# Earlier input loads, reordered ScalarE and VectorE work in the delta rule, and reordered block boundaries in a two-block fp32 transformer

**Profiler page.** How to read it: one execution, slowest core, us unless ns; L and a number is a source line. 1 busy time by engine, 2 the same in 40 slices (tenths; PEclk the granted TensorE clock), 3 DMA queues, 4 the chain that set the end, 5 groups by cost and what they waited for, 6 DMA issues and landing times.

```text
span 1247.8 us, 23366 instructions
## 1 busy us (share of the span) xinstructions
PE 1194.3 (96%) x8148; PEld 1078.2 (86%) x8148; DVE 714.5 (57%) x1513; ACT 705.1 (57%) x1319; POOL 879.8 (71%) x371
## 2 busy tenths in 40 slices
PE   8999899898999999999999999799999999999996
PEld 6988898777999998888999998778788887999996
DVE  4657667465766667446666666167344634444444
ACT  7667677455565556656655555565366445444442
POOL 5836643257888886726888896888778465988882
PEclk9999999999999999999999999899999999999999
DMA  7687522235866665524566664566556344666650
GB/s 274 198 162 168 157 90 85 69 105 166 241 197 188 191 194 166 170 67 128 168 194 189 194 199 143 168 187 186 168 165 223 102 131 139 187 187 192 182 162 34
DMA packets 61064, 203.27 MB, mean 163 GB/s; under 512 B 6320, under 2 KB 12720, under 8 KB 60864
## 3 DMA queue, kind: packets, MB, share of 16 engines
q1 hardware_dynamic: 53280, 192.96, 50.8%
q10 hardware_dynamic: 7712, 9.32, 3.7%
HBM read 198.07 MB, written 4.19 MB: 162 GB/s over the span
## 4 chain that ended last, share of the span: by engine, by line
PE 33%; issue 32%; POOL 31%; DVE 2%; DMA 1%; ACT 0%; POOLq 0%; SPq 0%; DVEq 0%; ACTq 0%
POOL wlo L167 31%; PE bank L180 8%; PE bank L181 8%; PE bank L182 8%; PE solve L182 2%; PE solve L181 2%; PE solve L180 2%; DMA raw<-in_stream 1%; PE bank L1718 0%; PE bank L1719 0%; DVE resid L2139 0%; POOL scr L2302 0%; DVE scr L2134 0%; PE bank L1644 0%; PE bank L1635 0%
## 5 line engine op out<-in xcount | busy, mean ns | idle before, releaser
L167 POOL TENSOR_TENSOR wlo<-raw,whi 128x1024 fp32r<-128x1024 f32 x363 | 874.7, 2435 | 345.5 <-ACT whi L163 343.9
L163 ACT ACTIVATE whi<-raw 128x1024 fp32r<-128x1024 f32 x364 | 381.1, 1055 | 138.1 <-PE bank L182 124.5
L180 PE MATMUL bank<-xhi,whi 128*128 128x256 f32 x936 | 271.3, 290 | 7.7 <-POOL wlo L167 4.0
L181 PE MATMUL bank<-xlo,whi 128*128 128x256 f32 x936 | 265.9, 284 | 0.0
L182 PE MATMUL bank<-xhi,wlo 128*128 128x256 f32 x936 | 265.7, 284 | 0.0
L180 PEld LDWEIGHTS bank<-xhi,whi 128*128 128x128 f32 x936 | 180.4, 193 | 11.2 <-POOL wlo L167 4.3
L180 PE MATMUL bank<-whi,xhi 128*128 128x512 f32 (+2 forms) x456 | 180.7, 396 | 8.1 <-issue 4.4
L181 PEld LDWEIGHTS bank<-xlo,whi 128*128 128x128 f32 x936 | 180.5, 193 | 1.2
L182 PEld LDWEIGHTS bank<-xhi,wlo 128*128 128x128 f32 x936 | 180.3, 193 | 0.0
L181 PE MATMUL bank<-wlo,xhi 128*128 128x512 f32 (+2 forms) x456 | 175.9, 386 | 0.0
L182 PE MATMUL bank<-whi,xlo 128*128 128x512 f32 (+2 forms) x456 | 175.8, 386 | 0.0
(11 more groups left out here) (414 smaller groups left out, 1729.8 us busy)
## 6 DMA issues: line engine op xcount, KB each, us to landing
raw<-in_stream SPq DMA_DIRECT2D x364, 512.0 KB, 3.7
band_scratch<-band ACTq DMA_DIRECT2D x1, 3072.0 KB, 35.2
area<-band_scratch ACTq DMA_DIRECT2D x2, 1024.0 KB, 8.9
resid<-in_x SPq DMA_DIRECT2D x2, 512.0 KB, 6.4
scr<-in_row_b_gate ACTq DMA_DIRECT2D x1, 1024.0 KB, 4.6
out<-resid SPq DMA_DIRECT2D x4, 256.0 KB, 2.0
tab<-in_tabs ACTq DMA_DIRECT2D x1, 640.0 KB, 10.7
area<-in_row_final ACTq DMA_DIRECT2D x1, 512.0 KB, 5.5
```

Source lines behind the costliest of these rows:

```text
L163: act.activation(whi[:, n.s, :], raw[:, n.s, :], ACT.Copy).then_inc(hi_ready, 1)
L167: pool.tensor_tensor(wlo[:, n.s, :], raw[:, n.s, :], whi[:, n.s, :].bitcast(F32), ALU.subtract).then_inc(lo_ready, 1)
L180: nc.tensor.matmul(out_ap, a_hi, b_hi, start=start, stop=False)
L181: nc.tensor.matmul(out_ap, a_hi, b_lo, start=False, stop=False)
```

**Old kernel.**

| what | value |
|---|---|
| median time, 3 runs | 1250.04 us (1249.17 to 1252.81) |
| profiled execution: its own time, its span | 1249.66 us, 1247.8 us |
| TensorE matmul busy | 1194.3 us (96%) |
| GpSimd (POOL) busy | 879.8 us (71%) |
| VectorE (DVE) busy, ScalarE (ACT) busy | 714.5 us (57%), 705.1 us (57%) |
| mean DMA rate over the span | 163 GB/s |
| granted TensorE clock, whole span | 0.99 |
| granted TensorE clock, 790 to 800 us and 280 to 290 us | 0.71, 0.86 |

**Reference program.**

```python
# first_block
h = x + gated_deltanet(rmsnorm(x))          # proj 1024 -> 6176, conv of width 4, delta rule in chunks of 64, gate silu(z), w_out 2048 -> 1024
h = h + conv_gated_mlp(rmsnorm(h))          # up 1024 -> 2 x 2816, conv of width 3, silu(gate) * val, down 2816 -> 1024
h = h + sliding_window_sink_attention(...)  # shared k and v, 16 heads of 64, window 128
h = h + conv_gated_mlp(rmsnorm(h))
x = rmsnorm(h)                              # final_norm_w
# second_block
h = rms_norm(x, pre_mix_norm)
proj = h @ w_in                             # GLA q, k, v, g, a and MLA c_q, c_kv, k_pe
y_a = gla_branch(...) @ w_o_gla
y_b = mla_branch(...) @ w_o_mla
g_a, g_b = split(sigmoid(h @ w_gate + b_gate))
x = x + rms_norm((g_a * y_a + g_b * y_b) @ w_out, post_mix_norm)
f = (silu(h2 @ w_ffn_gate) * (h2 @ w_ffn_up)) @ w_ffn_down   # h2 = rms_norm(x, pre_ffn_norm)
out = x + rms_norm(f, post_ffn_norm)

# delta rule, per head and chunk of 64 tokens
t_mat = inverse(I + strict_lower(k_beta @ k.T * decay))
v_new = t_mat @ v_beta - (t_mat @ (k_beta * exp(gc))) @ state
o     = (q * exp(gc)) @ state + (q @ k.T * decay) @ v_new
state = state * exp(gc_last) + (k * exp(gc_last - gc)).T @ v_new
```

**Change tried.**

- First microseconds: the rows of x are loaded ahead of the weights, the first unit is loaded without its padding (32 columns in place of 128 per block of rows), constants are loaded between later units, the transposes go to eight banks, and the first block of the query and key projection starts on half a unit. VectorE takes two of the four squares.
- Delta rule: ScalarE's pass of squares comes ahead of the decays, with an exponential issued early; the last gate (`silu_z(3)`) comes later; two of the four spread copies move to VectorE (`last_spreads`); the copy of `second_values` and VectorE's last tile copy come earlier in their steps; the scratch of the last three output roots (`root_out`, pairs 5 to 7) is PSUM and no longer the SBUF tile `root_tmp`.
- Borders: `raw_act` rounds the next units between its squares and splits; at the border of the two blocks GpSimd's weighting of the residual stands one unit earlier in its stream, three refills precede the root, and the rescaling of the residual comes after `chunk(1)`.
- Last FFN tiles: `up(20)` precedes `down(17)`, with the stream's order of units to match.

```diff
             square_of(2)
+            if key != "ffn2":
+                refill(act, last - 1)
+            if beside:
+                beside()
             for k in (4, 5):
                 hi_of(act, key, 0, k)
             square_of(3)
             for k in (6, 7):
                 hi_of(act, key, 0, k)
+            refill(act, last)
         def copy_root(act, key, bank):
             act.wait_ge(RS.bcast, RAW[key] + 1)
...
             up(19, 0)
+            up(20, 0)
             down(17, 0)
-            up(20, 0)
             up(21, 0)
             down(18, 0)
...
                 if b == 3:
                     pe.wait_ge(GT.copied, 1)
                 if b >= 4:
                     pe.wait_ge(CV.conv, b - 3)
-                weights_still(pe, unit(BASE["qk"] + b), [proj_bank(b)[:, 0:SEQ]], KD, 0)
+                if b == 0:
+                    n = unit(BASE["qk"])
+                    pe.wait_ge(FIRST.lo, 1)
+                    for k in range(KD):
+                        if k == 4:
+                            pe.wait_ge(lo_ready, n.u + 1)
+                        w = slice(k * P, k * P + P)
+                        mm = three(proj_bank(0)[:, 0:SEQ], whi[:, n.s, w], wlo[:, n.s, w], xhi[:, k, :], xlo[:, k, :],
...
                     act.activation(MD[own, ms, :], MU[own, ms, own], ACT.Copy).then_inc(DN.d_made, 1)
+            sum_squares(act, 13)
+            act.activation(root_tmp[:, 2:3], root_tmp[:, 0:1], ACT.Exp)
             decays(0)
-            sum_squares(act, 13)
             for i, src in ((EGC, GC), (DEC, DEC)):
...
                 if u % 4 == 3:
                     silu_z(u // 4)
-            for u in range(12, 16):
+            for u in (12, 13, 14):
                 refill(act, BASE["z"] + u)
-            silu_z(3)
             act.wait_ge(DN.solved, 1)
             act.activation(TN[32:64, :, 32:64], TN[32:64, :, 0:32], ACT.Copy).then_inc(DN.spread, 1)
+            act.wait_ge(unit_done, BASE["z"] + 16)
+            silu_z(3, (1, 0))
             act.wait_ge(DN.solved, 2)
-            for b in range(4):
+            for b in (1, 3):
                 own = slice(32 * b, 32 * b + 32)
                 act.activation(MU[own, :, own], UD[own], ACT.Copy).then_inc(DN.spread, 1)
...
+            for b in (0, 2):
+                own = slice(32 * b, 32 * b + 32)
+                dve.wait_ge(DN.solved, 2)
+                dve.tensor_copy(MU[own, :, own], UD[own]).then_inc(DN.unfolded, 1)
...
                 if i == 2:
                     pe.wait_ge(DN.tile_copied, 7 * q + 2)
-                    pe.wait_ge(DN.spread, 5)
...
+                if g > 5:
+                    pe.wait_ge(DN.rooted, g)
...
                 if i == 0:
-                    act.wait_ge(DN.spread, 5)
+                    act.wait_ge(DN.spread, 3)
                     for own in (slice(32, 64), slice(96, 128)):
                         act.activation(PM[own, 0:256], ps[0][own, 0:256], ACT.Copy).then_inc(DN.tile_copied, 1)
                 else:
+                    act.wait_ge(DN.unfolded, 2)
                     act.activation(PM[64:128, :], ps[0][64:128, :], ACT.Copy).then_inc(DN.tile_copied, 1)
...
                 c = n // 2
+                g = pair_at(n, 11)
+                if g is not None:
+                    second_values(g)
                 if n % 2 and n < 32:
                     conv_first(act, 16 + c)
-                for lag, stage in ((8, first_values), (16, split), (9, state), (10, query_states), (13, squares_of),
-                                   (11, second_values), (6, copy_v)):
+                if n == 1:
+                    refill(act, BASE["z"] + 15)
+                for lag, stage in ((8, first_values), (16, split), (9, state), (10, query_states), (13, squares_of), (6, copy_v)):
                     g = pair_at(n, lag)
+                    if n == 33 and stage is squares_of:
+                        copy_v(7)
                     if g is not None and (g, stage) != (7, copy_v):
                         stage(g)
-                if n == 33:
-                    copy_v(7)
                 q, i = tile_at(n)
                 if i in (0, 5):
...
             def root_out(g):
-                pad = ps[1] if g < 5 else root_tmp
+                pad = ps[1] if g < 5 else ps[4][:, SEQ:512]
                 w, tmp = (pad[:, 4 * i:4 * i + 4].rearrange("p (t r) -> p t r", t=NT) for i in range(2))
                 dve.wait_ge(DN.squares, 4 * g + 4)
                 if g < 5:
                     dve.wait_ge(CV.conv, 2 * g + 23)
+                elif g < 7:
+                    dve.wait_ge(DN.vn1, 2 * g + 4)
+                else:
+                    dve.wait_ge(DN.vn2, 8)
                 for t in range(NT):
...
                     conv_scaled(dve, 16 + n // 2)
+                if n == 1:
+                    last_spreads(dve)
+                q, i = tile_at(n)
+                if i == 7:
+                    tile_copy(q, i)
                 for lag, stage in ((12, second_out), (10, rest_of_values), (14, root_out), (15, gate), (16, split)):
                     g = pair_at(n, lag)
                     if g is not None:
                         stage(g)
-                q, i = tile_at(n)
-                if i in (2, 7):
+                if i == 2:
                     tile_copy(q, i)
                 if n % 2 and n < 32:
...
-            raw_act(act, "mix", "final", junk)
-            refill(act, BASE["cq"] - 2)
-            refill(act, BASE["cq"] - 1)
-            act.dma_start(W_A2[0:16, :], w_a2).then_inc(MX.w_a2, 16)
-            for n, (t, h, cols) in enumerate(BANKS):
+            def weighted_square(n):
+                t, h, cols = BANKS[n]
                 act.wait_ge(RS.weighted, n + 1)
                 square(act, "mix", n, scr[:, t, cols], junk2[:, t, cols])
+
+            raw_act(act, "mix", "final", BASE["cq"] - 1, junk, lambda: weighted_square(0))
+            for n in (1, 2, 3):
+                weighted_square(n)
+            act.dma_start(W_A2[0:16, :], w_a2).then_inc(MX.w_a2, 16)
             r = root_of("mix")
+            for k in range(3):
+                refill(act, BASE["cq"] + k)
             act.wait_ge(RS.root, RAW["mix"] + 1)
-            for t, h, cols in BANKS:
-                act.activation(resid[:, t, cols], scr[:, t, cols], ACT.Copy,
-                               scale=root_of("final")[:, t:t + 1]).then_inc(rescaled, 1)
-            act.wait_ge(rescaled, 4)
-            act.dma_start(scr[:].rearrange("p t c -> p (t c)"),
-                          rows["b_gate"].broadcast_to([P, 2 * D])).then_inc(MX.row_gate, 16)
             for name, n, dst, b0, width in (("cq", 4, CQ, 0, QL), ("ckv", 2, CKV, 2, KVL)):
-                for k in range(n - 1):
-                    refill(act, BASE[name] + k)
+                if name == "ckv":
+                    refill(act, BASE[name])
                 for t in range(NT):
                     copy(BASE[name] + n - 1, dst[:, t, :], ps[b0 + t][:, 0:width], scale=r[:, t:t + 1])
...
             chunk(1)
+            for t, h, cols in BANKS:
+                act.activation(resid[:, t, cols], scr[:, t, cols], ACT.Copy,
+                               scale=root_of("final")[:, t:t + 1]).then_inc(rescaled, 1)
+            act.wait_ge(rescaled, 4)
+            act.dma_start(scr[:].rearrange("p t c -> p (t c)"),
...
-        def load_x(sp):
+        H0, H1 = slice(0, 512), slice(512, D)
+
+        def load_start(sp):
             sp.dma_start(resid[:, 0, :], x[0:P, :]).then_inc(IN.x0, 16)
-            sp.dma_start(resid[:, 1, :], x[P:SEQ, :]).then_inc(IN.x1, 16)
+            sp.dma_start(resid[:, 1, H0], x[P:SEQ, H0]).then_inc(IN.x1, 16)
+            sp.dma_start(raw[:, 0, 0:BA], stream[0][:, 0:BA]).then_inc(landed[0], 16)
+            sp.dma_start(resid[:, 1, H1], x[P:SEQ, H1]).then_inc(IN.x1_rest, 16)
+            load_unit(sp, unit(1))
...
+            act.activation(whi[:, 0, 0:BA], raw[:, 0, 0:BA], ACT.Copy).then_inc(hi_ready, 1)
+            act.wait_ge(IN.a_norm, 16)
+            for k in range(KD):
+                act.wait_ge(TR.turned, k + 1)
+                act.activation(xhi[:, k, :], ps[k][:, 0:SEQ], ACT.Copy, scale=first_col[:, k:k + 1]).then_inc(TR.hi, 1)
+            act.wait_ge(landed[1], 16)
+            act.activation(whi[:, 1, H0], raw[:, 1, H0], ACT.Copy).then_inc(FIRST.hi, 1)
+            act.activation(whi[:, 1, H1], raw[:, 1, H1], ACT.Copy).then_inc(hi_ready, 1)
             round_unit(act, unit(2))
             act.wait_ge(IN.x1, 16)
-            squares_of_token_tile(1)
+            square(act, "a", 1, resid[:, 1, H0], scr[:, 1, H0])
+            act.wait_ge(IN.x1_rest, 16)
+            square(act, "a", 3, resid[:, 1, H1], scr[:, 1, H1])
...
+            dve.tensor_tensor(wlo[:, 0, 0:BA], raw[:, 0, 0:BA], whi[:, 0, 0:BA].bitcast(F32), ALU.subtract).then_inc(lo_ready, 1)
+            dve.wait_ge(IN.x0, 16)
+            for n, cols_ in ((0, H0), (2, H1)):
```

(100 more changed lines are left out.)

64 lines of the change are left out of this document (25 added, 39 removed).

**Effect.** Faster: a run takes 3.2% less time than it did.

The kernel after the change takes 1210.39 us (median; 1210.32 to 1210.57) against 1249.61 us for the kernel before in the same comparison: 39.2 us less, a ratio of 0.9682 with a 95% interval of 0.9664 to 0.9700. The forecast was 1229 us with a range of 1220 to 1238 us: the sign was right, the gain was nearly twice the forecast, and the time lies outside the range.

A forecast was written before the change was run, and what follows sets the result against it. The prediction took TensorE, busy for 96% of the span, to bound the kernel. Its terms, 8 + 6 + 2.4 + 1 + 1.5 + 3 = 21.9 us, gave about 1228 us, stated as 1229 us with a range of 1220 to 1238 us.

The forecast's parts named there:

- border of the two blocks: TensorE's 7.4 us wait for two weight rests where the blocks meet: 6.5 us off, plus 1.5 us for the clock.
- scratch of the last output roots: Two delta-rule waits of 3.4 and 2.9 us: moving the scratch to PSUM takes 5.5 us off, plus 0.5 us of clock.
- squares ahead of the decays: TensorE's wait of 2.8 us behind the squares: 1 us of it counted as gain.
- spread copies: Copies split over two engines end a TensorE wait of 2.4 us; all 2.4 us counted.
- start: First loads: rows ahead of weights bring first products some 4 us forward; first norm's root limits the gain to 3 us.
- ends of the FFN stages: TensorE's waits of 3.3 us at the FFN ends: 1.5 us counted as gain.
- The clock: Clock lost behind waits: 1.5 us regained at the border of the two blocks, 0.5 us at the last output roots.
- later waits that may take some of it back: Allowance for later waits reclaiming part of the gain: about 1228 us was raised to 1229 us.
- The strongest way to a slower time: Reordered ScalarE and VectorE work holds TensorE at borders, or spread copies take 2.3 us each: some 5 us added, 1255 us.

**Why the forecast had the sign and not the size.**

The main cause of the 39.2 us is that TensorE, the engine that bounds this kernel, waits less: its waits fell by 28.2 us, and with them went six stretches of 3.4 us at half the granted clock, 9.9 us of work. Putting four of the reorderings back into the changed kernel together costs 28.5 us, and one by one 11.4, 7.3, 6.4 and 4.9 us.

The forecast added six terms up to 21.9 us. By place, with the clock inside each term (us):

| part of the change | forecast | measured | measured how |
|---|---|---|---|
| border of the two blocks | 8 | 11.4 | put back alone |
| scratch of the last output roots | 6 | 7.3 | put back alone |
| order inside the steps of the delta rule | none | 6.4 | put back alone |
| squares ahead of the decays | 1 | 4.9 | put back alone |
| spread copies | 2.4 | 2.5 | from the two traces |
| start | 3 | 2.5 | from the two traces |
| ends of the FFN stages | 1.5 | 2.2 | from the two traces |
| sign on the rope table | none | 2.1 | from the two traces |
| sum | 21.9 | 39.3 | |

The first four are good to about 1 us each, so that the sum meets the 39.2 us so closely is in part luck. The last four were not put back one by one; all that was not put back is worth 9.8 us together.

- That TensorE bounds the kernel and that the change can only act on its waits held: across the FFN stages and from the border of the two blocks to the end the two traces have the same lengths to within 0.1 us, the ends of stages apart.
- The terms that were well sized: the start (forecast 3 us; the first products come 4.3 us earlier, but the end of the projections 2.5 us, held back by the root of the first norm as argued, for which TensorE waits 1.2 us) and the spread copies (2.4; the stretch to the first spread product is 2.5 us shorter).
- **The clock was a step that failed.** The forecast put down 1.5 us for the border and 0.5 us for the last output roots, and nothing elsewhere. Both were too little even by the windows that it read: means of 0.71 and 0.86 over 10 us are 2.9 and 1.4 us. Three more stretches at half clock stood where it gave the clock no term, and a mean of 0.91 or 0.94 over 20 us hid the same 3.4 us that a 5 us window shows as 0.66. In TensorE's work the size was off by 9.9 - 2 = 7.9 us; this lies inside the differences of the table and does not come on top. That the stretches hang on the waits is shown at the border: with matmuls on constants put into the waits of the kernel before, the weights arrived as late as ever, the clock stayed full there, and the border took 1.3 us less. That is less than the 3.1 us of work that its two stretches cost, since the second wait ends when its weights are ready and not earlier.
- **A term was left out: the steps of the delta rule.** Four waits stood in the list of waits of the kernel before and were given to no part of the change, though the change moves exactly the copies that end them forward in their steps ("issue" means that the profile shows no releaser; by the code these two waits end on the last tile copy of VectorE and the last copy of the values of ScalarE):

```profile
PE bank L180 <- issue: 4.4, 2, 2.3
...
PE bank L1118 <- ACT sinT L1181: 3.1, 2, 1.5
```

  With these orders alone put back the same four waits (1.5, 1.5, 2.1 and 2.3 us) returned and the kernel took 1216.7 us, 6.4 us more.
- **The squares ahead of the decays were mis-sized**: 1 us of a wait of 2.8 was counted. ScalarE's program, not the work, made all of that wait: ahead of the squares it stood still for 2.1 us, loaded a table for 1.3 us and made decays for 1.1 us. Put back alone it costs 4.9 us, since a stretch at half clock follows.
- **The border was mis-sized too, and half of its cause was wrong.** Its term was 8 us, 6.5 of 7.4 us of waits and 1.5 us of clock; put back alone it costs 11.4 us. In the two traces all of the waits went, and the stretch became 10.6 us shorter, 3.1 us of it by the clock. The forecast said that ScalarE, held by the root and the rescaling, rounds the weights late. GpSimd's timeline of the kernel before shows that for the second wait only, and then one line of ScalarE's:

```profile
780.28 5.02 POOL L2302 TENSOR_TENSOR scr<-resid,area 128x512 f32<-128x512 f32 x4
785.27 2.34 POOL L167 TENSOR_TENSOR wlo<-raw,whi 128x1024 fp32r<-128x1024 f32 x1
793.75 7.05 POOL L167 TENSOR_TENSOR wlo<-raw,whi 128x1024 fp32r<-128x1024 f32 x3 [6.14 <-ACT whi L163]
```

```profile
789.58 2.56 ACT L1802 ACTIVATE resid<-scr,stat 128x512 f32<-128x512 f32 x4 [3.52 <-DVE stat L1953]
```

  The first wait of 3.4 us ended with the rest of 785.27 us. Its unit had been rounded at 778.8 us, and it stood behind GpSimd's own weighting of the residual (5.0 us). That in turn stood behind a rest for which GpSimd had been idle for 8.2 us, because ScalarE rounded the unit only behind its squares and splits. In the kernel after the weighting starts with the border, at 741.1 us, and no longer 10 us into it. For the second wait (4.0 us) GpSimd stood idle for 6.1 us until ScalarE, behind the root (3.5 us) and the rescaling (2.6 us), rounded the unit, as forecast.
- The last roots: the cause was right, 6 us forecast, 7.3 us measured with the scratch put back into SBUF. A short operation there takes 2.3 us beside GpSimd and 0.17 us in PSUM.
- The ends of the FFN stages: 1.5 us forecast; they are 1.0 and 1.2 us shorter.
- **Overlooked: a sign on the rope table.** Two lines of the change move VectorE's multiplication of `sinT` by `rope_sign` from the end of the attention stage to the next block. The kernel before and then the kernel after, VectorE's timeline around the residual at that border:

```profile
574.38 1.96 DVE L1562 TENSOR_SCALAR sinT<-sinT,col 128x256 f32<-128x256 f32 x1 [0.25 <-ACT sinT L2189]
576.26 1.87 DVE L389 TENSOR_TENSOR resid<-resid,bank 128x512 f32<-128x512 f32 x3
```

```profile
548.77 2.03 DVE L395 TENSOR_TENSOR resid<-resid,bank 128x512 f32<-128x512 f32 x3
```

  The operation stood ahead of the residual that TensorE waited 2.1 us for; that stretch became 2.05 us shorter. This is read from the two traces and was not tried by itself.
- The allowance of 1 us for "later waits that may take some of it back" found little to act on: behind the border 437 us of work follow with 2.1 us of waits in both kernels, so a gain made before them arrives at the end whole. Inside the delta rule it did happen once: behind the spread copies the clock gave back 1.7 us, and a new wait of 1.2 us took most of it.
- The strongest way to a slower time, spread copies that wait 2.3 us each for GpSimd on VectorE, did not come: the two copies took 1.39 us together in the kernel after.

What stays open: why a stretch at half clock follows one wait and not another of like length. In the kernel before a wait of 2.9 us had none and one of 2.1 us had one; with matmuls on constants in three other waits the same 2.9 us had one; and one execution, of the changed kernel with the border put back, showed a stretch behind 1.2 us.

**What to carry to other kernels.**

List every wait of the engine that bounds the kernel, and for each find the one instruction whose place in another engine's program ends it. For a part of the change that touches that place, start from the whole wait and say what would be left of it: here the waits at the border, at the last output roots, behind the squares and at the spread copies went whole, while those in the steps of the delta rule fell from 7.4 to 3.6 us and those at the FFN ends from 3.3 to 1.1 us. Ask this of each wait by itself; the two at the border had different causes. Then read the granted clock in windows of a few microseconds behind each wait; here a stretch at half clock behind a wait of 2 to 4 us cost up to another 1.7 us, and averages over 20 us or more hid it. Where the stages behind have no waits of their own, do not discount the sum.

**What the runs showed of the hardware.**

A wait of TensorE of 2 to 4 us can cost more than its length: in the kernel before six waits of 2.1 to 4.0 us were each followed by 3.4 us at half the granted clock (1.5 to 1.7 us of work), while three of 2.1, 2.3 and 2.9 us were not, and matmuls on constants in the two waits at the border kept the clock at 1.00. The Trainium skill, "TensorE: Matmul & The Clock Gate", section "What's actually happening", says that the throttled state is the default and activity releases it; the run with these matmuls agrees at the border.

A chain of VectorE operations on 128x4 values in SBUF can pay GpSimd's instruction time over and over: three of them in a row took 2.26, 2.30 and 2.32 us beside GpSimd's rests of 2.4 us, and such operations took 0.16 us once GpSimd had no work. Two scalings of 128x2 values that are left in SBUF in the kernel after took 3.38 us beside GpSimd; in the kernel before they took 0.36 us where GpSimd stood idle.
